# VectorE takes the lead's subtraction from block 23 on, and eight gathered rows move from the lead to the tail

### What does this kernel compute?

```python
q = (ht @ w_q).reshape(T, PEER_HEADS, 2, PEER_HALF)
s1 = jnp.einsum('thd,hkd->thk', q[:, :, 0], keys1)
s2 = jnp.einsum('thd,hkd->thk', q[:, :, 1], keys2)
v1, i1 = lax.top_k(s1, PEER_TOPK)
v2, i2 = lax.top_k(s2, PEER_TOPK)
...
top, pos = lax.top_k(cand, PEER_TOPK)          # 16 of 16*16 sums, for each of 8 heads
eidx = jnp.take_along_axis(cidx, pos, axis=-1) # 128 experts of 16384 per token
gate = jax.nn.softmax(top, axis=-1)
act = jax.nn.gelu(jnp.einsum('thkd,td->thk', u[eidx], ht)) * gate
return jnp.einsum('thk,thkd->td', act, v[eidx])
```

### What was edited?

Two lists of numbers change. In `LOW_BY_DVE` the lead blocks 23, 24 and 35 to 39 join, so that all of 23 to 55 are there, 33 in place of 26. Of the rows, the lead takes 24 + 10 in place of 30 + 12, and the tail 46 + 22 in place of 40 + 20; the middle keeps its 282.

```diff
-LOW_BY_DVE = [n for n in range(LEAD) if 25 <= n < 35 or n >= 40]
+LOW_BY_DVE = [n for n in range(LEAD) if n >= 23]
 DVE_BEHIND = 11.0
-ROWS_LEAD, ROWS_TAIL = (30, 12), (40, 20)
+ROWS_LEAD, ROWS_TAIL = (24, 10), (46, 22)
```

### What did one profiled run look like?

The page is one execution under the profiler, slowest core; times in us unless marked ns, Lnnn a source line. Parts: engine busy times, 40 slices in busy tenths (PEclk is TensorE's granted clock), DMA queues, the critical chain, the costliest instruction groups (busy, mean ns, idle before and its releaser), DMA issues.

```text
span 1561.3 us, 23280 instructions
## 1 busy us (share of the span) xinstructions
PE 1511.7 (97%) x8404; PEld 1281.9 (82%) x8404; DVE 1394.7 (89%) x2992; ACT 594.7 (38%) x968; POOL 489.1 (31%) x422
## 2 busy tenths in 40 slices
PE   7999999899999999999899999999999999999997
PEld 5455654788899999999799989999889898888885
DVE  5887987799999899996899999999999999998897
ACT  3103431521555445543333333333333333434343
POOL 1000000232011411110555555555555555342230
PEclk9999999999999999999999999999999999999999
DMA  9864232221465878889999999999999999999993
GB/s 326 287 217 149 99 136 63 81 92 45 131 215 182 292 261 261 274 278 329 391 406 400 395 407 402 404 394 400 396 395 400 402 395 365 359 403 373 365 367 141
DMA packets 180570, 455.71 MB, mean 292 GB/s; under 512 B 15020, under 2 KB 81700, under 8 KB 178280
## 3 DMA queue, kind: packets, MB, share of 16 engines
q1 hardware_dynamic: 113600, 231.84, 41.4%
q0 software_dynamic: 57632, 209.78, 35.0%
q10 hardware_dynamic: 9224, 12.62, 2.3%
HBM read 421.63 MB, written 32.25 MB: 291 GB/s over the span
## 4 chain that ended last, share of the span: by engine, by line
PE 69%; DVE 3%; ACT 1%; DMA 1%; issue 1%; another core or an unknown queue 0%; DVEq 0%; ACTq 0%
PE peer_psum L1660 18%; PE peer_psum L1664 9%; PE peer_psum L1720 8%; PE peer_psum L1727 7%; PE peer_psum L1735 7%; PE peer_psum L1672 4%; PE peer_psum L1707 4%; PE peer_psum L1724 4%; PE peer_psum L1730 4%; PE peer_psum L1645 3%; PE peer_psum L1653 1%; DMA hT<-in_peer_v,eidx 1%; DVE s_all L1842 1%; DVE s_all L1838 0%
## 5 line engine op out<-in xcount | busy, mean ns | idle before, releaser
L1660 PE MATMUL peer_psum<-hH,hi_slots 128*128 128x320 f32 x1024 | 307.4, 314 | 8.0 <-ACT hi_slots L1603 4.3
L1660 PE MATMUL peer_psum<-hL,hi_slots 128*128 128x320 f32 x1024 | 301.9, 309 | 0.0
L1531 POOL DMA_INDIRECT hT<-in_peer_u,eidx x128 | 144.2, 1127 | 310.9 <-DVE dots L1802 271.8
L1567 ACT ACTIVATE hi_slots<-s_all 128x1024 fp32r<-128x1024 f32 x128 | 135.9, 1061 | 194.4 <-PE peer_psum L1735 194.4
L1531 POOL DMA_INDIRECT hT<-in_peer_v,eidx x128 | 148.7, 1162 | 176.6 <-DVE s_all L1811 164.8
L1660 PEld LDWEIGHTS peer_psum<-hH,hi_slots 128*128 128x128 f32 x1024 | 192.5, 188 | 13.5 <-issue 9.1
L1660 PEld LDWEIGHTS peer_psum<-hL,hi_slots 128*128 128x128 f32 x1024 | 192.6, 188 | 2.8
L1940 DVE TENSOR_TENSOR lo_slots<-s_all,hi_slots 128x1024 fp32r<-128x1024 f32 x128 | 156.3, 1221 | 21.7 <-ACT hi_slots L1567 21.5
L1664 PE MATMUL peer_psum<-hH,lo_slots 128*128 128x320 f32 x1024 | 171.0, 309 | 0.0
L1811 DVE SCALAR_TENSOR_TENSOR s_all<-hT,coef,s_all 128x1024 f32<-128x1024 f32 x126 | 161.2, 1279 | 5.7 <-DMA hT<-in_peer_v,eidx 4.3
L1802 DVE CUSTOM_DVE_ANT_0 hT<-hT,lot 128x1024 f32<-128x1024 f32 x128 | 155.6, 1219 | 4.6 <-DMA hT<-in_peer_u,eidx 3.0
(11 more groups left out here) (319 smaller groups left out, 2851.6 us busy)
## 6 DMA issues: line engine op xcount, KB each, us to landing
ring<-in_peer_u SPq DMA_DIRECT2D x128, 512.0 KB
s_all<-in_peer_v SPq DMA_DIRECT2D x128, 512.0 KB
gate_table<-lot SPq DMA_DIRECT2D x16, 1280.0 KB, 8.0
lot<-gate_table SPq DMA_DIRECT2D x16, 1280.0 KB
gelu_table<-s_all ACTq DMA_DIRECT2D x56, 160.0 KB
s_in<-gelu_table SPq DMA_DIRECT2D x56, 160.0 KB
x_sb<-in_w_mod POOLq DMA_DIRECT2D x8, 1024.0 KB, 8.6
lot<-in_peer_wq SPq DMA_DIRECT2D x8, 1024.0 KB, 5.6
```

The costliest lines, as they stand in the source:

```text
L1531: pool.indirect_dma_start(rows_of(j), None, A[table][0], bass.IndirectOffsetOnAxis(eidx[:, k:k + 1], 0)).then_inc(rows_in[j % RG], 16)
L1567: func(H[:, slot_of(w), :], vb[:, w % RING, :], ACT.Copy).then_inc(v_hi, 1)
L1660: mm(ps[:, bank, 0:TD], H[:, b, c * P:(c + 1) * P], h[:, c, T0:T], start=(c == 0 and h is hH), stop=False)
```

### How fast was the old version?

| | us |
|---|---|
| median of three runs | 1564.52 |
| lowest and highest | 1562.59, 1566.8 |
| the profiled execution's own time | 1563.4 |
| its span | 1561.3 |
| TensorE busy in the span | 1511.7 (97%) |
| VectorE busy | 1394.7 (89%) |
| ScalarE busy | 594.7 (38%) |
| lead, by TensorE's first transpose and its last score of block 55 | 393 to 741 |
| middle | 742 to 1329 |
| tail | 1329 to 1546, then the last output tiles |

### What was expected?

TensorE was taken as the bound, its savings counting only where VectorE does not end last. Lead +0.7, middle 0 and tail +1.2 gave +1.9 us on 1564.5, so 1566.4 us, range 1562.0 to 1569.8.

### Did it help?

The edit hardly moved the run time (+0.27%).

| | before | after |
|---|---|---|
| median, us | 1564.84 (17 runs, 1559.08 to 1568.93) | 1568.61 (17 runs, 1560.46 to 1574.04) |
| ratio | | 1.0027, 95% interval 1.0014 to 1.0040 |
| profiled execution: own time, span | 1563.4, 1561.3 | 1567.49, 1565.5 |

The changed kernel is 3.8 us slower in the median (2.2 to 6.3 by the interval). The forecast was 1566.4 us, with 1562.0 to 1569.8 as the range: the time lies in it, and the difference is under the 0.3% that counts as none here. It is twice the 1.9 us that the steps had added up to, so the median's nearness is in part luck; the two stages that the change touches, read singly, come closer.

The account below looks back on a forecast made before the run.

Parts of the forecast that it names:

- Blocks 23 and 24: Lead: VectorE's first added subtraction just in time for TensorE, 0.1 us lost at most, bad end 0.5; gain 0.9 us.
- Blocks 27 to 33: Lead: a 0.43 us gate wait goes, TensorE sets the pace and keeps 1.4 us up to VectorE's third choice copy.
- Blocks 33 to 39, the deciding term: Lead: VectorE's chain from the third choice copy ends last; TensorE's last gate step waits, lead 0.7 us later.
- Rival 1: Lead: TensorE keeps what it is given, lead -3.7 us and tail +1.2, so 1562.0 us; chance 0.11.
- Middle: Middle stage: same 282 rows at the same turns, taken as 0, with 2 us either way.
- Tail: Last stage: seven of eight added rows cost nothing, the other +1.2 us; ends +1.0 and +1.6.
- the eighth row: Tail, turn 136: a second row ahead of VectorE's final multiply-add of tile 0, passed on almost whole, +1.2 us.
- Rival 2: Tail becomes bound by DMA if the ceiling is below 387 GB/s; at 372, 6.2 us slower, 1572.6 us; chance 0.07.

Follow-up runs that it names:

- e0: The changed kernel itself run again, nothing altered: 1567.79 us, ratio 1.0014 to the kernel before.
- e1: Against the kernel before, only the eight rows moved, low parts made as before: 1565.88 us, ratio 1.0011.
- e2: Against the kernel before, only the seven subtractions given to VectorE, all rows left in place: 1568.65 us, ratio 1.0026.
- e5: Against the changed kernel, rows of blocks 33 to 39 gathered in 52 to 55, turn 136's second row in turn 139: 1564.83 us, ratio 0.9998 to before.
- e9: Against the changed kernel, six rows of blocks 33 to 38 gathered in 24 to 29, turn 136's second row in turn 139: 1562.35 us, ratio 0.9987 to before.
- e7: Against the changed kernel, 22 rows in the lead and 80 in the tail, tile 0's finish moved: 1575.19 us, ratio 1.0064 to before.
- e3: Against the changed kernel, the second row of turn 136 moved to turn 139: 1567.16 us, ratio 1.0010 to the kernel before.
- e4: Against the kernel before, only blocks 23 and 24 given to VectorE, rows as in the change, turn 136's second row in turn 139: 1562.11 us, ratio 0.9984.
- e8: Against the kernel before, VectorE subtracts for blocks 23 to 37 too, change's rows with three gathered earlier, turn 136's second in turn 139: 1562.10 us, ratio 0.9973.

### Why was the prediction right, and where not?

*Blocks 23 and 24.* 519.19 - 514.62 = 4.57 us, and then 523.69 - 519.19 = 4.50, for 4.40 predicted. "Just in time, with 0.1 us lost at most" was nearly right for the profiled execution: VectorE was last, and 0.3 us were lost in the two steps. It was the weakest step all the same, as it took the distance of two engines from one execution. TensorE comes up to 3 us earlier where its clock didn't fall ahead, and VectorE does not. In e0, the same kernel, that made a wait of 2.97 us with a fall of the clock behind it, 1.6 us net. The bad end for it, 0.5 us, was too small.

*Blocks 27 to 33.* The gain of 1.4 us at the third choice's copy: from the lead's start it came at 577.65 - 397.08 = 180.57 us, before at 574.71 - 392.85 = 181.86, so 1.3 us earlier. Right.

*Blocks 33 to 39, the deciding term.* The last gate step was to begin 0.7 us later: 644.92 - 397.08 = 247.84 for 639.90 - 392.85 = 247.05, 0.8 us later. The sum of steps, 1.63, 1.15 and 1.13 us each, held to 0.1 us: from the copy to TensorE's last gate step 644.92 - 577.65 = 67.27 us, for 640.6 - 573.3 = 67.3. e1 and e2 show its parts singly, e5 and e9 that relieving this chain frees the stretch from 33 to 40. Rival 1 fell. TensorE's waits for gate steps in the lead are 4.1 us in 9 (the first line below), not about 5, and e5 has none for VectorE's gates:

```profile
PE peer_psum L1672 <- DVE s_all L1842: 4.1, 9, 0.5
PE peer_psum L1653 <- ACT hi_slots L1542: 3.4, 2, 2.3
```

*Middle.* 0, with 2 us either way. Measured -2.2, and +3.6 in e0 with the same program and a fall of the clock near 760 us. The bound was too narrow by half for a single execution; a change in its level isn't shown.

*Tail.* +1.2 predicted for the eighth row, ahead of L1996. Measured +1.38 (1.40 in e1), a wait of 1.18 us right behind it, and nothing for the other seven. The term was a little too small. The row pair takes 1369.34 - 1366.75 = 2.59 us from its start to L1996's, and not 2 x 1.20: the second multiply-add adds into the result of the first, waits for it by the code, and starts 1.38 us after it. Rival 2 fell for this change, as 387 GB/s could be had: VectorE's waits in the tail, all of them, are again for ScalarE alone, beside the earlier trace rows:

```profile
DVE lo_slots L1940 <- ACT hi_slots L1567: 13.5, 30, 0.8
```

e7 shows the rival's mechanism, blocks of V that come late, though not its share of the 12.0 us. At 415 GB/s asked for it is plain, and at 387 (e3, e9) it just begins, so its point of decision lies from there on and not at 372. The 358 GB/s that the Trainium skill gives (DMA: Bandwidth & Descriptors, Where 436 GB/s comes from) were passed here with one core in use, 398 GB/s over the middle after the change and 390 in its tail.

*Sum.* The two stages that the change touches give 0.8 + 1.4 = 2.2 us, for 1.9 predicted. The medians say 3.8 in one series and 2.2 in the other (1.0014 x 1565.58), of the same kernel. The 1.6 us between them are not told apart by the two intervals, which overlap. The longer wait at block 23 in some executions would add to the 2.2; how often it comes can't be read from executions without a profile, so this stays open.

### What carries over to other kernels?

When work moves from a full engine to a nearly full one, sum the receiver's chain from its last synchronising wait to the next; the gain ends where that sum passes the giver's time, here two blocks given away gain about 0.9 us on top of the moved rows (e4 for e1), and all seven are a loss of 3.2 us from block 33 to 40 (e2). A distance between two starts that was read from operations with nothing to wait for is too short where each needs the last one's result, 1.38 us for 1.20 here. A pause of an engine is a place for a gather only if the queues have one at the same time, and in a kernel whose clock falls in some executions a hand-over that two engines reach within 0.1 us of each other in one trace can be 3 us of waiting in the next.

### What was not expected of the hardware?

*The clock falls in some executions and not in others, behind waits of nearly the same length.* TensorE of the kernel before, after a wait of 2.36 us in the lead:

```profile
437.03 0.73 PE L1653 MATMUL peer_psum<-hi_slots,minus_one 128*128 128x512 f32 x2 [2.36 <-ACT hi_slots L1542]
```

with the window behind it, clock third from the right:

```profile
440.00:445.00 5.00, 5.00 (x37) 4.90 (x36) 4.86 (x5) 2.64 (x4) 0.00 (x0) 1.00 0.57 206
```

The same place in e8, a wait of 2.46 us, and its window, with the clock at 0.66:

```profile
441.03 1.22 PE L1656 MATMUL peer_psum<-hi_slots,minus_one 128*128 128x512 f32 x2 [2.46 <-ACT hi_slots L1545]
```

```profile
440.00:445.00 5.00, 3.97 (x18) 3.73 (x19) 4.86 (x14) 2.44 (x3) 0.00 (x0) 0.66 0.67 261
```

The two executions differed before that. Near 397 us the clock had been at 1.2 GHz for 3.4 us in the kernel before and for 6.8 us in e8, as the same window shows, before and then e8:

```profile
394.00:404.00 10.00, 8.94 (x53) 8.55 (x54) 9.68 (x64) 5.81 (x6) 0.00 (x0) 0.83 0.39 123
394.00:404.00 10.00, 7.80 (x35) 7.27 (x36) 8.96 (x56) 3.38 (x4) 0.23 (x1) 0.66 0.46 134
```

The fall near 440 us came in all five executions with 6.8 us there (e1, e4, e7, e8, e9) and in none of the other seven. Whether the one brings the other, or both have one cause, no run shows.

Most falls last about 3.4 us. The one in e0 behind the wait at block 23 cost 1.6 us, and e0, without one near 397, came to block 22 3.0 us sooner than the change's first execution did. The falls ahead of it, with the waits that they stand behind, made the start of the lead vary from 392.7 to 397.1 us over the profiled executions with its code unchanged, more than anything that the change does. That is why these effects were read by stretches, and only then set beside the medians.
